# Expert weights loaded as plain fp32 and rounded by ScalarE and GpSimd

### What is the reference?

```python
cap = 2 * L // 16                                    # 256 tokens of 2048 per expert
aff = softmax(h @ w_router)                          # (B, L, 16)
gates, idx = lax.top_k(aff.swapaxes(1, 2), cap)
xs = h[idx]                                          # (16, 256, 1024) for each sequence
a = silu(xs @ w_gate) * (xs @ w_up)                  # 1024 -> 2048
y = (a @ w_down) * gates                             # 2048 -> 1024
out = zeros(L, D).at[idx].add(y)
```

### What does the change do?

All expert weights are issued from SyncE's queue as plain fp32 into the same places. ScalarE rounds a block's gate and up part in place with a copy, GpSimd its down part. The products wait for the rounding. In the router stage the weights are now issued ahead of the 8 MiB of `acc`, and VectorE's wait for `acc` moves to its first use.

```diff
+        sraw_t = at("sraw", 131072, [128, 12288])      # fp32 views of SR and RB
+        rbraw_t = at("rbraw", 65536, [128, 16384])
...
         # rt_sp
+            moe_w_sp(sp, 0, NS + 2)
             for tc in range(16):
                 sp.dma_start(out=acc[:, tc, :], in_=h2_d[tc * 128:(tc + 1) * 128, :]).then_inc(s_acc, 16)
...
         # rt_act
+            for f in range(NS + 2):
+                round_gu_act(act, f)
...
         def moe_sp(sp):
             load_ln(sp, 3)
+            moe_w_sp(sp, NS + 2, 256)
...
-        def moe_w_pool(pool, f0, f1):
+        def moe_w_sp(sp, f0, f1):
             for f in range(f0, f1):
                 ex, fb = divmod(f, 16)
                 i, _, last = slot(f)
                 if last is not None:
-                    pool.wait_ge(s_gu, 2 * last + 2)
-                pool.dma_start(out=wgu_f[i], in_=wgu_d[ex, fb]).then_inc(s_wgu[i], 16)
+                    sp.wait_ge(s_gu, 2 * last + 2)
+                sp.dma_start(out=raw_gu[i], in_=wgu_d[ex, fb]).then_inc(s_wgu[i], 16)
                 if last is not None:
-                    pool.wait_ge(s_down, last + 1)
-                pool.dma_start(out=wd_b[i], in_=wd_d[ex][fb * 128:(fb + 1) * 128, :]).then_inc(s_wd[i], 16)
+                    sp.wait_ge(s_down, last + 1)
+                sp.dma_start(out=raw_d[i], in_=wd_d[ex][fb * 128:(fb + 1) * 128, :]).then_inc(s_wd[i], 16)
+
+        def round_gu_act(act, f):
+            i, uses, _ = slot(f)
+            act.wait_ge(s_wgu[i], 16 * (uses + 1) if i < NS else 32)
+            act.copy(wgu_f[i], raw_gu[i]).then_inc(s_rgu, 1)
+
+        def round_wd_pool(pool, f):
+            i, uses, _ = slot(f)
+            pool.wait_ge(s_wd[i], 16 * (uses + 1) if i < NS else 32)
+            pool.tensor_copy(wd_b[i], raw_d[i]).then_inc(s_rwd, 1)
...
         # moe_pool, after the gather of the next expert
-                moe_w_pool(pool, 16 * ex + 7, min(16 * ex + 23, 256))
+                for f in range(16 * ex + 7, min(16 * ex + 23, 256)):
+                    round_wd_pool(pool, f)
...
         # gate_up_pe
-            pe.wait_ge(s_wgu[i], 16 * (uses + 1))
+            pe.wait_ge(s_rgu, f + 1)
         # down_pe
-            pe.wait_ge(s_wd[i], 16 * (uses + 1))
+            pe.wait_ge(s_rwd, f + 1)
...
         # moe_act, for each block f
                 if f + 1 < 256:
                     silu_act(act, f + 1)
+                if NS + 2 <= f + 3 < 256:
+                    round_gu_act(act, f + 3)
...
         # moe_dve
-            dve.wait_ge(s_acc, 256)
...
                 if ex:
+                    if f == 16:
+                        dve.wait_ge(s_acc, 256)
                     add_dve(dve, ex - 1, fb)
...
         # gpsimd, router stage
-                moe_w_pool(pool, 0, 7)
+                for f in range(NS + 2):
+                    round_wd_pool(pool, f)
```

More of the change, by code:

```diff
@@ L1558, in build @@
         iota = Fb(0, 2048)
-        s_wgu = [sem("w_gate_up_loaded%d" % i) for i in range(NS + 2)]
-        s_wd = [sem("w_down_loaded%d" % i) for i in range(NS + 2)]
+        s_wgu = [sem("w_gate_up_loaded%d" % i) for i in range(NS)] + [sem("w_step%d_loaded" % i) for i in (5, 6)]
+        s_wd = [sem("w_down_loaded%d" % i) for i in range(NS)] + s_wgu[NS:]
         s_iota, s_gath = sem("iota_loaded"), sem("tokens_gathered")
@@ L1573, in slot @@
             return n % NS, n // NS + 1, f - NS if n >= NS else n
+        raw = [sraw_t[:, i * 3072:(i + 1) * 3072] for i in range(4)] + [rbraw_t[:, 7168:10240], rbraw_t[:, 4096:7168]]
+        raw_gu = [r[:, 0:2048] for r in raw] + [rbraw_t[:, 2048:4096]]
+        raw_d = [r[:, 2048:3072] for r in raw] + [rbraw_t[:, 15360:16384]]
+        s_rgu, s_rwd = sem("gate_up_rounded"), sem("down_rounded")
         def moe_sp(sp):
             load_ln(sp, 3)
-        def moe_w_pool(pool, f0, f1):
+            moe_w_sp(sp, NS + 2, 256)
+        def moe_w_sp(sp, f0, f1):
             for f in range(f0, f1):
@@ L1623, in gate_up_pe @@
             ex, fb = divmod(f, 16)
-            i, uses, _ = slot(f)
+            i = slot(f)[0]
             if fb == 0:
```

### Where does the old version spend its time?

The page is one execution under the profiler, slowest core; times in us unless marked ns, Lnnn a source line. Parts: engine busy times, 40 slices in busy tenths (PEclk is TensorE's granted clock), DMA queues, the critical chain, the costliest instruction groups (busy, mean ns, idle before and its releaser), DMA issues.

```text
span 2673.8 us, 39692 instructions; the slowest of 8 cores (2655.2 to 2673.8 us)
## 1 busy us (share of the span) xinstructions
PE 2254.1 (84%) x12151; PEld 1802.1 (67%) x12151; DVE 1374.6 (51%) x2587; ACT 899.0 (34%) x1563; POOL 467.9 (17%) x764
## 2 busy tenths in 40 slices
PE   5789999879888699997498988899898888888873
PEld 4644444347777497786487777788787777777751
DVE  5546767744884543375414444444444443444458
ACT  5357777745774544431010111111111111111113
POOL 0000000002543000001022222222222222222214
PEclk9999999969998799997589999999999999999995
DMA  6110000010011223124789999999999999999962
GB/s 207 37 36 13 13 13 9 1 58 28 25 35 54 87 80 119 32 80 134 254 275 333 331 333 334 331 331 329 330 332 331 333 333 332 333 332 332 332 207 118
DMA packets 101730, 504.91 MB, mean 189 GB/s; under 512 B 13189, under 2 KB 14234, under 8 KB 66842
## 3 DMA queue, kind: packets, MB, share of 16 engines
q0 software_dynamic: 87840, 459.68, 54.7%
q1 hardware_dynamic: 13690, 42.71, 4.9%
HBM read 483.46 MB, written 16.78 MB: 187 GB/s over the span
## 4 chain that ended last, share of the span: by engine, by line
PE 55%; DMA 19%; DVE 11%; issue 7%; ACT 5%; SPq 2%; DVEq 1%; POOL 0%; ACTq 0%; PEld 0%; PEldq 0%; POOLq 0%
DMA SR<-w_gate_up 14%; PE psum L1632 12%; PE psum L1659 5%; PE psum L374 5%; PE psum L467 5%; PE psum L1091 4%; PE psum L1645 3%; PE psum L440 3%; PE psum L454 3%; DVE acc L1758 3%; PE psum L1608 3%; PE psum L223 1%; DMA acc<-h 1%; DMA RB<-w_gate_up 1%; ACT SR L546 1%
## 5 line engine op out<-in xcount | busy, mean ns | idle before, releaser
L1632 PE MATMUL psum<-RB,SR 128*128 128x256 f32 x3264 | 452.4, 294 | 60.8 <-DMA SR<-w_gate_up 58.9
L1632 PEld LDWEIGHTS psum<-RB,SR 128*128 128x128 f32 x3264 | 425.5, 199 | 97.0 <-issue 91.6
L1744 DVE TENSOR_TENSOR RB<-sgt,psum 128x256 fp32r<-128x256 f32 x256 | 107.7, 421 | 655.6 <-ACT sgt L1694 655.6
L1694 ACT ACTIVATE sgt<-psum 128x256 f32<-128x256 f32 x256 | 98.6, 385 | 899.2 <-PE psum L1632 899.2
L1758 DVE TENSOR_TENSOR acc<-acc,psum 128x512 f32<-128x512 f32 x480 | 306.8, 679 | 1.5 <-PE psum L1659 1.3
L546 ACT ACTIVATE SR<-psum 128x1024 fp32r<-128x1024 f32 x256 | 259.3, 1025 | 107.0 <-PE psum L454 90.9
L1659 PE MATMUL psum<-RB 128*128 128x512 f32 x960 | 268.5, 402 | 10.2 <-DVE RB L1751 9.7
L1587 POOL DMA_DIRECT2D SR<-w_down x204 | 108.4, 531 | 738.7 <-PE psum L1645 723.4
L374 PE MATMUL psum<-RA,SR 128*128 128x512 f32 x896 | 228.3, 405 | 10.3 <-DMA SR<-w_hg 8.5
L1645 PE MATMUL psum<-SR,RB 128*128 128x512 f32 x816 | 221.1, 393 | 0.0
L579 DVE TENSOR_TENSOR zacc<-zacc,SR 128x1024 f32<-128x1024 f32 x160 | 195.8, 1224 | 29.1 <-ACT SR L546 17.7
(11 more groups left out here) (282 smaller groups left out, 3338.9 us busy)
## 6 DMA issues: line engine op xcount, KB each, us to landing
SR<-w_gate_up POOLq DMA_DIRECT2D x204, 1024.0 KB
SR<-w_down POOLq DMA_DIRECT2D x204, 512.0 KB, 14.9
RB<-w_gate_up POOLq DMA_DIRECT2D x52, 1024.0 KB, 51.8
RB<-w_down POOLq DMA_DIRECT2D x52, 512.0 KB, 53.9
x<-x SPq DMA_DIRECT2D x16, 512.0 KB, 5.9
SR<-w_hg POOLq DMA_DIRECT2D x16, 512.0 KB, 3.9
kvw<-w_kv POOLq DMA_DIRECT2D x16, 512.0 KB, 3.9
h<-wos SPq DMA_DIRECT2D x16, 512.0 KB, 2.6
```

The costliest lines, as they stand in the source:

```text
L1632: ins = pe.matmul(ps[4 + f % 2][:, h * 256:(h + 1) * 256], wgu_b[i][:, h, j, :], xs3[ex % 2][:, j, :], start=j == 0, stop=j == 7)
L1744: dve.tensor_tensor(actT[f % 2], sgt[f % 2], ps[4 + f % 2][:, 256:512], ALU.mult).then_inc(s_hid, 1)
```

### What were the times without the change?

| | |
|---|---|
| median of 3 runs | 2673.5 us (2671.6 to 2795.65) |
| profiled execution | 2675.38 us, span of its slowest core 2673.8 us |
| spans of the 8 cores | 2655.2 to 2673.8 us |
| PE, DVE, ACT, POOL busy | 84%, 51%, 34%, 17% of the span |
| router stage, about 1250 to 1350 us | PE 14.65 and 30.71 us busy of 50 us each |
| expert stage, 1600 to 1800 us | PE 180.13, DVE 87.80, ACT 24.99, POOL 47.47 us busy of 200 us; 332 GB/s |

### What was predicted before the run?

The prediction took the expert stage's weight transfers as the bound, with TensorE close behind. It summed 2673.5 - 44 (faster plain weights) + 4 (rounding delay) = 2634 us, range 2600 to 2690.

### Did it help?

The edit cost 0.83% of the run time.

| | before | after |
|---|---|---|
| median | 2673.5 us (2671.57 to 2795.65) | 2700.59 us (2689.5 to 2787.51, 5 runs) |
| ratio to before | | 1.0083, 95% interval 1.0067 to 1.0100 |
| profiled execution; span of its slowest core | 2675.38; 2673.8 us | 2689.5; 2687.9 us |
| PE, DVE, ACT, POOL busy | 84, 51, 34, 17% | 85, 52, 51, 17% |

The kernel is slower by 0.83%, about 22 us. The medians also hold executions in which one die ran disturbed; the ratio leaves them out.

What follows compares the result with a forecast made beforehand.

Steps and rivals of the forecast that it cites:

- What bounds the stage: Expert stage, about 1350 to 2550 us: transfers set the pace at 332 GB/s, 4.74 us a block, with TensorE following closely.
- At most 63 us to win: Expert stage: TensorE idles 50.3 + 12.7 us for weights before the gate and up product; beyond that it bounds the stage.
- The rate term: Expert stage's weight transfers: plain weights come 3.7% faster, 344 GB/s, 1169 us instead of 1213, 44 us less.
- The prices of the rounding: Per block: ScalarE's 128x2048 about 1.9 us, GpSimd's 128x1024 about 1.8 us; both fit into 4.6 us.
- It delays the use by 2 us but not the rate: Rounding issued three blocks ahead delays a landing's use; only first and last blocks show it, 2 to 4 us.
- The rival: ScalarE's in-order wait and rounding hold buffers; 1.9 us shows every fourth block, 122 us, about 2795 us; over 2% slower: 0.17.

### Why was the prediction wrong?

The forecast was 2634 us, a gain of 1.5%; the kernel took 2700.59 us, a loss of 0.83%. Main cause, in two parts. The plain queue brings the weights no faster, because reading HBM sets the rate with either queue: the plain queue alone, without rounding, came to 0.9998 of the kernel before. And the rounding, put into ScalarE's and GpSimd's in-order streams, makes the transfers run dry once per expert: in one step of TensorE, the one behind the product that makes a later expert's token list, the DMA engines' share is 0.60, where it is 0.97 with the same queue and no rounding. In a stage that the transfers bound, that time is lost.

- **What bounds the stage: right.** The forecast said that the transfers set the pace from about 1350 to 2550 us, at 332 GB/s. With the source of the same transfers moved into SBUF the kernel took 2589.45 us, 0.9672 of the kernel before.
- **At most 63 us to win: somewhat low.** This was read from TensorE's waits for weights between 1400 and 2500 us. The page before has 60.8 + 14.7 = 75.5 us of them over the whole run. Taking HBM out gave 77 us by the medians, 87 us by the ratio (69 to 106 by its interval).
- **The rate term, minus 44 us: the step that failed.** The prediction divided megabytes by a queue's share of the engines, got 314 GB/s for the rounding queue and 326 for the plain one, and took the quotient for a rate. On one chip, full, the rounding queue moved 336 GB/s at 104.7% and the plain queue 336 GB/s at 99.3%. The term is 0, within about 4 us (0.9984 to 1.0013). The share adds up how long packets are under way, which depends on where they come from: read from SBUF, the same loads took 16% less of it per byte (84.8% for 371.91 MB in 1080 us, against 94.8% for 353.81 MB in 1100 us). That the share stood at 104.8% should have warned that it is no measure of speed. The Trainium skill, DMA: Bandwidth & Descriptors, section "Where 436 GB/s comes from", gives about 358 GB/s per core as the limit on the HBM side and 435 GB/s on the SBUF side, and says that the HBM side binds for HBM to SBUF. The traces agree in kind: 332 to 337 GB/s from HBM on eight cores, and slices of up to 418 from SBUF.
- **The prices of the rounding: right for ScalarE, high for GpSimd.** 1904 ns against an estimate of 1.9 us (twice the 1025 ns of the row that it came from would have been 2.05 us); 1065 ns against 1.8 us.
- **"It delays the use by 2 us but not the rate", plus 4 us: the second step that failed.** With the rate term at 0, this term is the whole loss, about 22 us (18 to 27 by the interval). Busy time fitted, order did not. ScalarE takes silu f+1, rounding f+3, silu f+2: a rounding that waits for its block to land holds up a silu whose product has long ended. VectorE's additions stand behind that silu, and the first transposition of an expert behind the additions; the step with it went from 5.38 to 8.19 us. The transfers still run full in that step. They run dry later, behind the token list, during which no load is issued for some 11 us. With all waits and their order kept, but only 16 columns of each part rounded, the share there was 0.81 and the kernel lost 0.34%; with the whole change 0.60 and 0.83%. That these idle transfers are the loss is concluded from the two going together, and from the transfers bounding the stage. The late silu alone does not settle whether they run dry: with the rounding queue and ScalarE's copy added the step with the transposition took 8.00 us and the share there was 1.00, and with both roundings on GpSimd 5.38 us and 0.80. How much the time that a rounding holds a buffer adds was not tested by itself.
- **The rival.** "The ring of five no longer covers the transfers" was named as the way to a slower time, at 122 us. The mechanism was real and the price was not: it shows once per expert, and not in every fourth block.
- **What stays open.** The part beyond 0.34% comes with the time of the roundings. With ScalarE's rounding whole and GpSimd's cut to 16 columns the ratio was 1.0040 (1.0003 to 1.0077), too wide to divide it; the share behind the token list was 0.66, which leans to ScalarE's rounding as the larger part. VectorE's selection rises from 417 to 510 ns beside GpSimd's rounding, and TensorE's idle time ahead of the scatter from 8.9 to 34.4 us, but nearly all of that idle time is also there without GpSimd's rounding (32.8 us with GpSimd's part cut to 16 columns, 31.6 us with both parts cut). The rounding queue with ScalarE's copy added lost 0.30%, although its transfers did not run dry; the cause of that is not shown.

With both roundings on GpSimd, ScalarE's order was that of the kernel before and the step with the transposition was back at 5.38 us, yet the kernel took 1.0053. Two things stand against it there, and no run separates them. VectorE's selection slowed to 888 ns, and TensorE waited 49.9 us for it ahead of the scatter; and the transfers ran dry behind the token list (0.80).

### What carries over to other kernels?

Before a transfer is made "cheaper", ask what limits its rate: a share of over 100% with a steady rate says that the engines are full, not which end holds them, and megabytes per share is no rate. Work that waits for a transfer, put into an in-order stream ahead of work that does not, passes the transfer's wait on to everything behind it, however small its busy time; here the waits and their order alone cost 0.34%, and the idle time appeared on rows of other engines. The step of TensorE that grew most was not where the transfers idled: in a stage that transfers bound, look for the stretch in which their share falls. And moving work off the transfer gains nothing there unless the transfer itself gets shorter.

### What did the runs show of the hardware?

- The transfer that rounds fp32 to fp32r on its way moves as many bytes a second from HBM as the plain one: 336 GB/s each on the slowest core, with all eight cores loading.
- The same copy of 128x2048 from fp32 to fp32r takes ScalarE 1904 ns; on GpSimd the kernel with both roundings there shows about the same:

```profile
L1603 POOL CAST SR<-sraw 128x2048 fp32r<-128x2048 f32 x178 | 348.5, 1958 | 281.1 <-DMA sraw<-w_gate_up 281.0
```

- VectorE's 128x256 selection, which reads two operands from SBUF, took 417 ns without GpSimd's rounding, 510 ns with 1.06 us of it a block, and 888 ns with 3.1 us of it; the additions, with one operand from PSUM, stayed at 679 to 681 ns. The Trainium skill, SBUF — State Buffer, section "Who interferes with whom", says that a VectorE instruction with two SBUF inputs contends with a GpSimd instruction that reads SBUF, and one with at most one SBUF input, outside its 2-port modes, does not. The traces agree: 888 against 417 ns, and 681 against 679 ns.
